# One-hot columns of the token weights: two of four move from VectorE to GpSimd

### What is the reference?

```python
def peer_ffn(h, wq, k1, k2, u_tab, v_tab):
...
        eidx = jnp.take_along_axis(cidx, sel, axis=-1)
        gate = jax.nn.softmax(best, axis=-1)
        act = jax.nn.gelu(jnp.einsum('thkd,td->thk', u_tab[eidx], xb, preferred_element_type=jnp.float32),
                          approximate=False)
        return jnp.einsum('thk,thkd->td', (gate * act).astype(v_tab.dtype), v_tab[eidx])
```

### What does the change do?

GpSimd makes the columns of the first two tokens of each group, with the same instruction on the same tiles. It waits for the same semaphores that VectorE waited for, and keeps its gathers, the two of groups 15 and 31 after the columns of groups 17 and 33. VectorE keeps the rows and the products.

```diff
@@ block.gpsimd
                 for g in range(max(x.STEPS_Q, 1), x.STEPS_U):
                     x.gather(pool, g - 1 + RING)
-                for g in range(x.STEPS_U, after_w):
-                    x.gather(pool, g - 1 + RING)
+                pool.wait_ge(umade, NK)
+                pool.wait_ge(tkept, 8)
+                for k in range(groups):
+                    if k >= 2:
+                        pool.wait_ge(wmade, k - 1)
+                    for u in range(2):
+                        t = 4 * k + u
+                        ins = pool.tensor_scalar(hot_j[k % 2][:, u, :], m.iota[:], jT[:, t:t + 1], gT[:, t:t + 1], ALU.is_equal, ALU.mult)
+                    ins.then_inc(js_made, 1)
+                    if k - 2 in breaks:
+                        x.gather(pool, breaks[k - 2] - 1 + RING)
                 for g in range(after_w, P):
                     x.gather(pool, g - 1 + RING)
@@ block.vector
-                def rows_and_columns(k):
+                def rows_of(k):
                     if k >= 2:
                         dve.wait_ge(wmade, k - 1)
                     dve.tensor_tensor(hot_i[k % 2], m.iota[:].unsqueeze(1).broadcast_to([P, 4, NK]),
                                       iT[:, 4 * k:4 * k + 4].unsqueeze(2).broadcast_to([P, 4, NK]), ALU.is_equal).then_inc(is_made, 1)
-                    for u in range(2):
-                        t = 4 * k + u
-                        ins = dve.tensor_scalar(hot_j[k % 2][:, u, :], m.iota[:], jT[:, t:t + 1], gT[:, t:t + 1], ALU.is_equal, ALU.mult)
-                    ins.then_inc(js_made, 1)
-
                 dve.wait_ge(umade, NK)
                 dve.wait_ge(tkept, 8)
-                rows_and_columns(0)
-                rows_and_columns(1)
+                rows_of(0)
+                rows_of(1)
...
                     if k + 2 < groups:
-                        rows_and_columns(k + 2)
+                        rows_of(k + 2)
```

### Where does the old version spend its time?

The page is one execution under the profiler, slowest core; times in us unless marked ns, Lnnn a source line. Parts: engine busy times, 40 slices in busy tenths (PEclk is TensorE's granted clock), DMA queues, the critical chain, the costliest instruction groups (busy, mean ns, idle before and its releaser), DMA issues. The chain is left out here.

```text
span 2842.1 us, 35458 instructions
## 1 busy us (share of the span) xinstructions
PE 2450.5 (86%) x13616; PEld 2076.2 (73%) x13616; DVE 1519.2 (53%) x3439; ACT 733.3 (26%) x1821; POOL 436.3 (15%) x534
## 2 busy tenths in 40 slices
PE   6957466799999868999989986788999996799997
PEld 4635123478999857999967764365899996699996
DVE  1043222267886587555421556715788757955553
ACT  2134344123332174111021122102233315611111
POOL 1000575000112201111100120000011121112110
PEclk9976676899999999999989986699999999999998
DMA  7645686246889925999823304314488995299992
GB/s 285 242 180 208 199 288 227 104 163 245 334 343 387 426 115 205 427 426 426 366 81 119 119 5 162 149 59 193 167 338 332 366 425 237 82 425 425 424 424 103
DMA packets 103528, 726.86 MB, mean 256 GB/s; under 512 B 13298, under 2 KB 15929, under 8 KB 25409
## 3 DMA queue, kind: packets, MB, share of 16 engines
q1 hardware_dynamic: 56257, 405.82, 36.1%
q0 software_dynamic: 47104, 318.79, 28.5%
HBM read 711.43 MB, written 13.18 MB: 255 GB/s over the span
## 5 line engine op out<-in xcount | busy, mean ns | idle before, releaser
L2133 PE MATMUL exp_ps<-hT,exp_w 128*128 128x192 f32 x4096 | 677.9, 329 | 28.8 <-ACT expin_big L2187 16.5
L2133 PEld LDWEIGHTS exp_ps<-hT,exp_w 128*128 128x128 f32 x4096 | 672.0, 192 | 34.6 <-DMA exp_w<-in_peer_ud_dram 13.9
L2169 PE MATMUL exp_ps<-expin_big,exp_w 128*128 128x192 f32 x4096 | 669.9, 327 | 0.8 <-DMA exp_w<-in_peer_vd_dram 0.4
L2169 PEld LDWEIGHTS exp_ps<-expin_big,exp_w 128*128 128x128 f32 x4096 | 665.1, 190 | 5.9 <-DMA exp_w<-in_peer_vd_dram 4.7
L2028 DVE CUSTOM_DVE_ANT_0 expin_uv<-expin_uv,expin_htok 128x1024 f32<-128x1024 f32 x256 | 313.4, 1225 | 386.5 <-DMA expin_uv<-in_peer_uv_dram,expin_expert 385.2
L2022 POOL DMA_INDIRECT expin_uv<-in_peer_uv_dram,expin_expert x256 | 254.5, 994 | 1699.5 <-DVE expin_otok L2042 1324.7
L2042 DVE SCALAR_TENSOR_TENSOR expin_otok<-expin_uv,expin_ws,expin_otok 128x1024 f32<-128x1024 f32 x256 | 328.1, 1282 | 9.6 <-ACT expin_ws L2037 9.0
L2033 ACT ACTIVATE expin_acts<-expin_dots 128x1 f32<-128x1 f32 x256 | 51.4, 201 | 733.4 <-DVE expin_dots L2028 733.4
L2156 PE MATMUL exp_psw<-hT 128*128 128x128 f32 x768 | 118.0, 304 | 75.1 <-DVE hT L2243 42.6
L356 PE MATMUL ssd_in_ps<-hT,ssd_in_w 128*128 128x320 f32 x640 | 175.1, 437 | 0.0
L356 PE MATMUL peer_q_ps<-hT,expin_big 128*128 128x320 f32 x512 | 146.1, 445 | 27.5 <-DMA expin_big<-in_peer_wq_pk_dram 27.5
(11 more groups left out here) (378 smaller groups left out, 2504.6 us busy)
## 6 DMA issues: line engine op xcount, KB each, us to landing
exp_w<-in_peer_ud_dram SPq DMA_DIRECT2D x128, 1024.0 KB, 7.6
exp_w<-in_peer_vd_dram SPq DMA_DIRECT2D x128, 1024.0 KB, 9.7
norm_w<-in_ada_pk_dram SPq DMA_DIRECT2D x12, 2048.0 KB, 8.4
attp_w<-in_ada_pk_dram SPq DMA_DIRECT2D x12, 2048.0 KB, 8.2
ssd_in_w<-in_ssd_w_in_pk_dram SPq DMA_DIRECT2D x20, 1024.0 KB, 4.8
expin_big<-in_peer_wq_pk_dram SPq DMA_DIRECT2D x16, 1024.0 KB, 4.9
ab_in_w<-in_ab_w_in_pk_dram SPq DMA_DIRECT2D x10, 1024.0 KB, 10.3
state_h<-in_state_ssmT_dram SPq DMA_DIRECT2D x8, 1024.0 KB, 7.6
```

Source lines behind the costliest of these rows:

```text
L2133: ins = pe.matmul(ps[j % 6][:, 0:TD], wt[n % STREAM][:, u * D + c * P:u * D + (c + 1) * P], m.hT[:, c, 0:TD], start=(c == 0), stop=(c == K ...
L2169: ins = pe.matmul(acc[c // 2][:, (c % 2) * TD:(c % 2 + 1) * TD], wt[n % STREAM][:, u * D + c * P:u * D + (c + 1) * P], chunk[:, j, :], sta ...
```

### How long did it take before?

| | |
|---|---|
| median of three runs | 2843.85 us |
| profiled execution | 2843.86 us, span 2842.1 us |
| TensorE busy (matmul) | 2450.5 us, 86% of the span |
| VectorE busy | 1519.2 us, 53% |
| ScalarE busy | 733.3 us, 26% |
| GpSimd busy | 436.3 us, 15% |
| the weights' stretch, layer 0 | about 1002 to 1095 us from the span's start |

### Faster or slower?

About level: a run takes 0.35% more time than it did.

The change made the kernel slower by a little: 2851.75 us against 2841.48 us (medians of 20 runs each), ratio 1.0035 with a 95% interval of 1.002 to 1.005. The profiled execution of after, with a span of 2859.6 us, is the slowest of its 20 (2861.66 us; the fastest took 2841.50 us). Where the weights of layer 0 begin it was already 9.2 us behind the profiled execution of before (1011.78 against 1002.57 us), and nothing changed ahead of that point. So I compare the lengths of stretches and not the spans.

A forecast was written before the change was run, and what follows sets the result against it. VectorE's 1.72 us per group was taken as the bound, ScalarE's 1.50 us as the next; with a 1.53 us period, 96 groups times (1.72 - 1.53) is 18 us, and 2843.85 - 18 gives 2826 us, range 2808 to 2856 us.

The forecast's parts named there:

- VectorE bounds the stretch, and a shorter stretch moves the end almost one for one: Where token weights are made (48 groups in each of two layers), VectorE never rests, 1.72 us a group; saving shortens the kernel.
- The next bound is ScalarE at 1.50 us a group: In the token weights, ScalarE makes the other two columns; when it was behind, its line came again after 1.50 us.
- A column on GpSimd takes 0.35 to 0.5 us: Estimate for one 128-element column on GpSimd, from 317 and 606 ns instructions; 0.7 to 1.0 us for two.
- the collision: GpSimd and VectorE get in each other's way reading the same kind of memory; 0.21 for slower by over 0.5%.
- The loop of GpSimd's pair, TensorE's passes and the freed buffer takes 1.3 to 1.6 us a group and lies close to the bound: GpSimd's two columns wait until TensorE has read the buffer of two groups before; 2.6 to 3.2 us for two groups.
- the sum: Over the token weights: 96 groups times (1.72 - 1.53) is 18 us, and 2843.85 - 18 is 2826 us.
- The pair fits in the period, so 1.53 us a group: GpSimd's two columns, 0.7 to 1.0 us, fit in ScalarE's 1.50 us, so a weights group was taken as 1.53 us.
- the prediction's sentence on what could make the kernel slower: Engines hinder each other, or a GpSimd column takes 0.8 us or more: 1.9 us a group, 2861 us; slower chance 0.21.
- the buffer loop: GpSimd's two columns start only once TensorE has read the buffer of two groups before; 1.3 to 1.6 us a group.

### Why was the prediction wrong?

The forecast was 2826 us, 18 us faster than before; measured were 2851.75 us against 2841.48 us, 10.3 us slower. The main cause: GpSimd's two columns became the longest work of a group, and VectorE's rows, one tensor_tensor per group that reads two inputs from SBUF, made them longer still. A column took 974 ns in the mean, the pair about 1.95 us, where VectorE had needed 1.71 us for everything it did in a group.

Two runs show that the rows' second SBUF input turned the sign. The rows compare the numbers 0 to 127 (the counting vector) with the choices of four tokens. With either one of these two inputs moved to PSUM and nothing else changed, all columns took 0.78 to 0.83 us, and the kernel was faster than before: 2828.44 against 2843.62 us with the counting vector in PSUM, and 2830.40 against 2843.19 us with the choices there. With GpSimd reading a copy of the counting vector, so that the two engines no longer read the same tile, it stayed slow, 2852.78 against 2843.19 us.

Step by step:

- *VectorE bounds the stretch, and a shorter stretch moves the end almost one for one.* Right. Four kernels with shorter stretches gained 0.8 to 1.0 us for each us that their two stretches lost: with the counting vector in PSUM these shrank by 16.4 us and the time by 15.2 us, with the choices there by 16.1 and 12.8 us. In the kernel as changed they grew by 11.9 us in the profiled executions, and the medians by 10.3 us.
- *The next bound is ScalarE at 1.50 us a group.* Right as far as ScalarE goes. With GpSimd's columns cut to 16 elements a group took 1.47 us in the mean and the kernel 2819.28 us. In the kernel as changed GpSimd's bound lay above it.
- *A column on GpSimd takes 0.35 to 0.5 us.* Wrong, the first failed step. It takes 0.79 us undisturbed. The estimate drew a line through a tensor_scalar of 64 elements (317 ns) and a tensor_tensor of 256 (606 ns), other forms with other operands: the tensor_scalar multiplies and adds with one operand per partition and a constant, the column compares and multiplies with two operands per partition. By itself this error cost little: with the collision taken away the pair is 1.57 us, and the kernel ends at 2828.44 us, 15.2 us faster than before in place of the 18 us forecast.
- *The loop of GpSimd's pair, TensorE's passes and the freed buffer takes 1.3 to 1.6 us a group and lies close to the bound.* Not the bound. In layer 0's stretch of 102.0 us GpSimd was busy for 94.5 us and waited for TensorE for 5.0 us. The limit was the length of its own pair, which the sum had taken as 1.0 us at most.
- *The pair fits in the period, so 1.53 us a group.* Wrong, the decisive step: it took for granted that GpSimd works undisturbed. A group took 1.85 us in the mean, against about 1.57 us with the collision taken away, and 2851.75 us against 2828.44 us. The collision, or a column of 0.8 us or more, stood only in the prediction's sentence on what could make the kernel slower, with 1.9 us a group and 2861 us. Both kinds of trouble came (the collision, and a column of 0.79 us), and 1.85 us a group is near that figure, though by another way: the sentence put rows and pair one behind the other in the buffer loop, and in the trace they overlap and GpSimd works almost without rest. The collision deserved more weight, since the rows run in every group and GpSimd reads SBUF most of the time.

That 2851.75 us lies inside the stated range of 2808 to 2856 us is owed to the width of the range; the time moved the other way than forecast.

The Trainium skill, SBUF — State Buffer, section "Who interferes with whom", states that a VectorE instruction with two SBUF inputs contends with a GpSimd instruction that reads SBUF, and that one with at most one SBUF input, outside VectorE's two-port modes, does not. The traces agree: columns of up to 1.34 us behind the rows of one group, 0.79 to 0.80 us for the 57 that started while the product (one SBUF input) was running, and 0.78 to 0.83 us at all times once one input of the rows was in PSUM. The Trainium skill, SBUF — State Buffer, section "SBUF: two separate sides", says that whoever starts first keeps the port pair for the whole instruction while the other fully blocks. Where rows start first the trace fits that: a column ends some 1.35 us after the rows' start, whether it began 0.02 or 0.42 us behind them, as if it began its 0.79 us only when the rows were done. Where rows start inside a column it doesn't: they took 0.73 us in place of 0.68 us, though over half a microsecond of the column was still to run, and there the measurement decides.

Two things are left open; neither is the cause. The first is the clock. TensorE's granted clock was 0.85 of full speed over layer 0's stretch, against 0.91 before and 0.90 with the counting vector in PSUM. Within the stretch it was 0.84 in an early part and 1.00 in the late part, so it stood longer than before at the lower of its two levels, 1.2 GHz; no run shows what brought it down. The passes were busy for 63.9 us against 59.6 us with the counting vector in PSUM. Little of the 13.6 us between those two stretches can have come from that directly: GpSimd waited for TensorE for 5.0 us in the one and 4.2 us in the other, while GpSimd's own busy time went from 76.3 to 94.5 us. Whether slower passes help to bring about the slower rhythm, no run took apart.

The second is how often each of two rhythms comes. After the second gathered step of a layer the changed kernel took 1.64 us a group, less than the 1.71 us before the change, and about 2.0 us ahead of it. With GpSimd reading its own copy one layer kept the faster rhythm throughout (92.9 us, against 96.2 us before the change) and the other had the slower one (102.1 us). So the share of the two decides how much the change loses, and runs without a profile do not show it.

### What carries over to other kernels?

Before work moves to GpSimd, find the same instruction form with the same kinds of operands in a trace, or measure it; 350 ns on VectorE was 790 ns here. Then look at what VectorE does at that time: here an instruction with two SBUF inputs stretched GpSimd's, and moving one small input to PSUM ended that and left VectorE's instruction at 0.68 us. Move only as much as fills the gap: one column instead of two gave 2822.06 us where two gave 2851.75 us.

### What did the hardware show that was not expected?

Rows (VectorE, 128x512, two SBUF inputs) and columns (GpSimd, 128x128) disturb each other unequally. Rows first: a column goes from 0.79 to as much as 1.34 us, and to 2.31 us where a gathered step came on VectorE right behind the rows. Column first, in the late part of a stretch: the rows go from 0.68 to 0.73 us (0.80 us at the most in any group) and the next column, which starts while they run, from 0.79 to 0.87 us. The same program shows two rhythms, one of about 2.0 us and one of 1.64 us a group, and in both layers it passed from the first to the second behind the second gathered step.

A tensor_scalar of GpSimd with two operands per partition took 423 ns for 16 elements and 790 ns for 128, so by an estimate from these two most of a short one is a fixed part.
